# Page gathers limited to four in flight, page weights turned in groups of four, maxima and norm factors in halves, strips added behind the recurrence, and square roots in place of logarithm and exponential

## The diff under test

In block 2: GpSimd waits for page n-4 to land before it starts page n (`IN_FLIGHT`). The maximum over the second half of the scores, the one over the first half having been taken in the loop (`smax0`), and the maximum of both replace the one over all 2049. The page weights are turned in four groups of four pages into four banks: two groups ahead of the first page products, the third ahead of the second products, the fourth ahead of the third; VectorE copies each group. The new token's part goes first. The exponential of the norm factors and the two products on keys and rates are made in halves, which stand behind the copies on VectorE's list. The adding of the strips (line 768) and its add to the new value leave the block; `o4` moves to an address that lives on.

In block 4 the strips are added first: TensorE's 16 passes, then VectorE's add, between the two clearing steps. The norms take a square root on ScalarE and a reciprocal on VectorE in place of logarithm and exponential; a root of a constant ahead of it (`root_set`) loads the table. At the end the squares are taken quarter by quarter behind the adds, the gain of the upper half is multiplied in before the factor is known, and ScalarE makes the upper half of the output while VectorE makes the lower. A tile (`cex`) is placed behind two small ones.

```
@@ page stage
+        IN_FLIGHT = 4
+        def page_landed(eng, n):
+            eng.wait_ge(page_in[n % SLOTS], 16 * (n // SLOTS + 1))
                 for n in range(2 * PAGES):
                     if n >= SLOTS:
                         pool.wait_ge(P.sem, P.at(f"sp{(n - SLOTS) // 8}"))
+                    if n >= IN_FLIGHT:
+                        page_landed(pool, n - IN_FLIGHT)
...
                 pe.wait_ge(V_.sem, V_.at("comb_n"))
-                for n in range(PAGES):
-                    mm = pe.matmul(ps[:, 2, n * HEADS:n * HEADS + HEADS], sc[:, n * PAGE:n * PAGE + PAGE], comb[:, :], start=True, stop=True)
-                mm.then_inc(P.next("ws"), 1)
-                pe.matmul(ps[:, 3, 0:HEADS], C("ones")[0:16, :], comb_n[:, :], start=True, stop=True).then_inc(P.next("wn"), 1)
-                pe.wait_ge(V_.sem, V_.at("ws"))
+                pe.matmul(ps[:, 4, 0:HEADS], C("ones")[0:16, :], comb_n[:, :], start=True, stop=True).then_inc(P.next("wn"), 1)
+                def weights_turned(m):
+                    for n in range(4 * m, 4 * m + 4):
+                        mm = pe.matmul(ps[:, (2, 3, 6, 7)[m], (n - 4 * m) * HEADS:(n - 4 * m) * HEADS + HEADS], sc[:, n * PAGE:n * PAGE + PAGE],
+                                       comb[:, :], start=True, stop=True)
+                    mm.then_inc(P.next(f"ws{m}"), 1)
+                weights_turned(0)
+                weights_turned(1)
                 for m in range(PAGES // 4):
+                    if m in (1, 2):
+                        weights_turned(m + 1)
+                    pe.wait_ge(V_.sem, V_.at(f"ws{m}"))
                     for g in G4:
-                        page_wait(PAGES + 4 * m + g)
+                        page_landed(pe, PAGES + 4 * m + g)
...
-                pe.wait_ge(V_.sem, V_.at("o4"))
-                pe.wait_ge(A.sem, A.at("o4"))
-                for h in range(HEADS):
-                    mm = pe.matmul(ps[:, 5, h:h + 1], o4[:, h * 128:h * 128 + 128], C("strip")[:, h:h + 1], start=True, stop=True)
-                mm.then_inc(P.next("ot"), 1)
...
-                act.activation(nr[:, :, :], nr[:, :, :], ACT.Exp, scale=-0.5).then_inc(A.next("rt"), 1)
+                for s in range(2):
+                    act.activation(nr[:, 4 * s:4 * s + 4, :], nr[:, 4 * s:4 * s + 4, :], ACT.Exp, scale=-0.5).then_inc(A.next(f"rt{s}"), 1)
...
-                    did(dve.reduce_max(scol[r16, 0:1], sc[:, :], AX.X), "smax")
+                    did(dve.reduce_max(scol[r16, 7:8], sc[:, PAST // 2:], AX.X), "smax1")
+                    did(dve.reduce_max(scol[r16, 0:1], scol[r16, 6:8], AX.X), "smax")
...
+                    if step_ == 6:
+                        dve.wait_ge(A.sem, A.at("sc03"))
+                        step(dve.reduce_max(scol[0:16, 6:7], sc[:, 0:PAST // 2], AX.X), "smax0")
                 softmax()
+                dve.wait_ge(P.sem, P.at("wn"))
+                step(dve.tensor_tensor(yf[...], kv_s[...], ps[:, 4, 0:HEADS], ALU.mult), "ov")
                 dve.wait_ge(ws_zeroed, 1)
+                for m in range(4):
+                    dve.wait_ge(P.sem, P.at(f"ws{m}"))
+                    step(dve.tensor_copy(ws[:, 4 * m:4 * m + 4, 0:HEADS], ps[:, (2, 3, 6, 7)[m], 0:4 * HEADS].rearrange("p (a b) -> p a b", a=4)), f"ws{m}")
+                for s in range(2):
+                    dve.wait_ge(A.sem, A.at(f"rt{s}"))
+                    step(dve.tensor_tensor(kk[:, 4 * s:4 * s + 4, :], kk[:, 4 * s:4 * s + 4, :], nr[:, 4 * s:4 * s + 4, :], ALU.mult), f"unit{s}")
+                for s in range(2):
+                    dve.wait_ge(V_.sem, V_.at(f"unit{s}"))
+                    step(dve.tensor_tensor(au[:, 4 * s:4 * s + 4, :], kk[:, 4 * s:4 * s + 4, :], au[:, 4 * s:4 * s + 4, :], ALU.mult), f"rates{s}")
                 dve.wait_ge(P.sem, P.at("pv"))
                 step(dve.tensor_copy(o4[:, 512:1024], ps[:, 1, :]), "o4")
@@ block 4, TensorE's start
+                for h in range(HEADS):
+                    mm = pe.matmul(ps[:, 7, h:h + 1], o4[:, h * 128:h * 128 + 128], C("strip")[:, h:h + 1], start=True, stop=True)
+                mm.then_inc(PD.next("ot"), 1)
@@ block 4, VectorE's start
                 mixed(dve.memset(y_r[:, :, CH:OWN], 0.0), "zy")
+                dve.wait_ge(PD.sem, PD.at("ot"))
+                over = yf[:, HEADS:, CH:CH + 1].rearrange("p a o -> p (a o)")
+                mixed(dve.tensor_tensor(over, ps[:, 7, 0:HEADS], over, ALU.add), "ot")
                 mixed(dve.memset(yf[:, HEADS:, OWN - 1:OWN], 0.0), "zd")
@@ norms, ScalarE
+                def root_set(n):
+                    act.activation(scol[T, 1, 4:5], C("ones")[T, 0:1], ACT.Sqrt).then_inc(AF.next(f"ws{n}"), 1)
+                def root(n):
+                    if n < 3:
+                        root_set(n)
+                    act.wait_ge(VF.sem, VF.at(f"ms{n}"))
+                    act.activation(rs(n), rs(n), ACT.Sqrt).then_inc(AF.next(f"rt{n}"), 1)
...
-                rms(3, q_tok[T, :])
+                root_set(3)
+                for b in B4:
+                    cs = slice(512 * b, 512 * b + 512)
+                    act.wait_ge(VF.sem, VF.at(f"x3_{b}"))
+                    act.activation(q_tok[T, cs], x[T, cs], ACT.Square, accum_out=scol[T, 0, 4 + b:5 + b]).then_inc(AF.next(f"sq3_{b}"), 1)
+                root(3)
+                act.wait_ge(VF.sem, VF.at("pw3"))
+                act.activation(x[T, 1024:], gfin[T, 1024:], ACT.Copy, scale=rs(3)).then_inc(AF.next("y1"), 1)
@@ norms, VectorE (mean_square; the end)
+                        did(dve.reduce_sum(ss(3), scol[T, 0, 4:8], AX.X), "ss3")
+                    did(dve.tensor_scalar(rs(n), ss(n), 1.0 / D, 1e-6, ALU.mult, ALU.add), f"ms{n}")
+                    dve.wait_ge(AF.sem, AF.at(f"rt{n}"))
+                    did(dve.reciprocal(rs(n), rs(n)), f"pw{n}")
...
                 add_to_x(3, NALL)
+                step(dve.tensor_tensor(gfin[T, 1024:], x[T, 1024:], gfin[T, 1024:], ALU.mult), "xg")
                 mean_square(3)
-                for s in range(2):
-                    cs = slice(1024 * s, 1024 * s + 1024)
-                    step(dve.scalar_tensor_tensor(x[T, cs], x[T, cs], rs(3), gfin[T, cs], ALU.mult, ALU.mult), f"y{s}")
+                step(dve.scalar_tensor_tensor(x[T, 0:1024], x[T, 0:1024], rs(3), gfin[T, 0:1024], ALU.mult, ALU.mult), "y0")
```

More of the change, by code:

```diff
@@ L852, in _ @@
                         step(dve.tensor_copy(sc[:, PAST:PAST + 1], ps[0:16, 5, 0:1]), "snew")
+                    if step_ == 6:
+                        dve.wait_ge(A.sem, A.at("sc03"))
+                        step(dve.reduce_max(scol[0:16, 6:7], sc[:, 0:PAST // 2], AX.X), "smax0")
                 softmax()
-                dve.wait_ge(P.sem, P.at("ws"))
+                dve.wait_ge(P.sem, P.at("wn"))
+                step(dve.tensor_tensor(yf[:, HEADS:2 * HEADS, CH:CH + 1].rearrange("p a o -> p (a o)"),
+                                       kv_s[:, HEADS:2 * HEADS, 0:1].rearrange("p a o -> p (a o)"), ps[:, 4, 0:HEADS], ALU.mult), "ov")
@@ L862, in _ @@
-                step(dve.tensor_tensor(au[:, :, :], kk[:, :, :], au[:, :, :], ALU.mult), "rates")
+                for m in range(4):
[4 more added lines that the diff above has]
+                    step(dve.tensor_tensor(kk[:, 4 * s:4 * s + 4, :], kk[:, 4 * s:4 * s + 4, :], nr[:, 4 * s:4 * s + 4, :], ALU.mult), f"unit{s}")
@@ L863, in _ @@
+                for s in range(2):
+                    dve.wait_ge(V_.sem, V_.at(f"unit{s}"))
+                    step(dve.tensor_tensor(au[:, 4 * s:4 * s + 4, :], kk[:, 4 * s:4 * s + 4, :], au[:, 4 * s:4 * s + 4, :], ALU.mult), f"rates{s}")
                 dve.wait_ge(P.sem, P.at("pv"))
                 step(dve.tensor_copy(o4[:, 512:1024], ps[:, 1, :]), "o4")
-                dve.wait_ge(P.sem, P.at("ot"))
-                dve.wait_ge(V_.sem, V_.at("ov"))
-                step(dve.tensor_tensor(yf[:, HEADS:2 * HEADS, CH:CH + 1].rearrange("p a o -> p (a o)"), ps[:, 5, 0:HEADS], ov[:, :], ALU.add), "ys")
@@ L1459, in rms @@
                     act.activation(to, x[T, :], ACT.Square, accum_out=ss(n)).then_inc(AF.next(f"sq{n}"), 1)
-                    act.wait_ge(VF.sem, VF.at(f"ms{n}"))
-                    act.activation(rs(n), rs(n), ACT.Ln).then_inc(AF.next(f"ln{n}"), 1)
-                    act.wait_ge(AF.sem, AF.at(f"ln{n}"))
-                    act.activation(rs(n), rs(n), ACT.Exp, scale=-0.5).then_inc(AF.next(f"rt{n}"), 1)
+                    root(n)
                 act.activation(dec[:, :].unsqueeze(2), cum[:, :, SEQ:SEQ + 1], ACT.Exp, scale=-DECAY).then_inc(AD.next("dec"), 1)
@@ L1532, in _ @@
                         act.wait_ge(VF.sem, VF.at(f"z{n - 2}"))
+                    if n == 0:
+                        act.wait_ge(VF.sem, VF.at("pw2"))
                     act.activation(sg[T, n % 2, :], ps[T, 2 * (n % 2), :], ACT.Sigmoid, scale=rs(2)).then_inc(AF.next(f"sg{n}"), 1)
@@ L1586, in mean_square @@
                 def mean_square(n):
```

(13 more changed lines are left out.)

49 lines of the change are left out of this document (19 added, 30 removed).

## The computation

```
h  = rmsnorm(x) @ w_in                      # RWKV projections r,k,v and low ranks; q,k,v of attention
yr = rwkv7(...)                             # per head and token: S = S*w + (S a) b^T + v k^T ; y = S r
                                            # with kk = k*k_k / |k*k_k| per head, a = -kk, b = kk*sigmoid(...)
o  = softmax_1(q k) v - lam * softmax_2(q k) v   # 8 heads with two maps each; samples: 16 pages of 128
                                            # cached tokens, by a page table, and the new token
x += concat(yr, rmsnorm(o)) @ w_o
x += softmax(rmsnorm(x) @ w_cq @ mk^T) mv @ w_co # 256 memory tokens
x += (silu(h @ w_gate) * (h @ w_up)) @ w_down    # h = rmsnorm(x), hidden width 5632
y  = rmsnorm(x)
```

## Where the time went without the edit

| what | value |
|---|---|
| time, median of 3 runs | 1562.91 us (1562.72 to 1673.97) |
| the profiled execution's own time | 1571.03 us |
| its span (core 0, the slowest) | 1569.2 us |
| spans of cores 0 to 3 | 1569.2, 1562.6, 1563.7, 1564.6 us |
| spans of cores 4 to 7 | 1557.7, 1550.3, 1555.7, 1546.9 us |
| busy: TensorE, its weight loads, VectorE, ScalarE, GpSimd | 92%, 71%, 60%, 46%, 7% |
| mean transfer rate over the span | 199 GB/s |

### Its profile

The page is one execution under the profiler, slowest core; times in us unless marked ns, Lnnn a source line. Parts: engine busy times, 40 slices in busy tenths (PEclk is TensorE's granted clock), DMA queues, the critical chain, the costliest instruction groups (busy, mean ns, idle before and its releaser), DMA issues.

```text
span 1569.2 us, 26861 instructions; the slowest of 8 cores (1546.9 to 1569.2 us)
## 1 busy us (share of the span) xinstructions
PE 1445.4 (92%) x11928; PEld 1114.0 (71%) x11928; DVE 946.0 (60%) x1027; ACT 724.7 (46%) x690; POOL 103.7 (7%) x110
## 2 busy tenths in 40 slices
PE   5899999999998859999899999998989999999996
PEld 4789999999998438888798877764545545554543
DVE  4533432354544557777685656564778878777775
ACT  5432222222221445555464445354576666666664
POOL 0100000000000522324100000000000000000000
PEclk9899999899999769999899999999999999999998
DMA  8144122533231850000278686689999999999992
GB/s 253 69 162 154 68 75 81 121 122 134 108 135 38 284 172 28 3 4 3 69 253 284 246 273 227 211 293 302 318 342 339 336 337 341 336 337 339 340 336 103
DMA packets 52971, 312.97 MB, mean 199 GB/s; under 512 B 7268, under 2 KB 11508, under 8 KB 18678
## 3 DMA queue, kind: packets, MB, share of 16 engines
q1 hardware_dynamic: 48216, 294.47, 55.6%
q0 software_dynamic: 4640, 16.79, 3.2%
HBM read 305.42 MB, written 5.81 MB: 198 GB/s over the span
## 4 chain that ended last, share of the span: by engine, by line
PE 29%; DMA 16%; DVE 3%; ACT 3%; issue 1%; DVEq 0%; ACTq 0%
DMA post_raw<-w 16%; PE ps L1726 9%; PE ps L1916 7%; PE ps L1789 6%; PE ps L1804 5%; DVE post_low L231 2%; ACT post_high L227 1%; PE ps L1874 0%; PE ps L1857 0%; ACT q_tokens L1459 0%; PE ps L1749 0%; ACT L1461 0%; ACT act_hi L1454 0%; PE ps L1825 0%; DVE q_tokens L1674 0%
## 5 line engine op out<-in xcount | busy, mean ns | idle before, releaser
L231 DVE TENSOR_TENSOR post_low<-post_raw,post_high 128x2048 fp32r<-128x2048 f32 x212 | 482.5, 2289 | 131.8 <-ACT post_high L227 131.2
L227 ACT ACTIVATE post_high<-post_raw 128x2048 fp32r<-128x2048 f32 x212 | 404.5, 1916 | 272.6 <-DMA post_raw<-w 159.2
L644 PE MATMUL ps<-h_hi,in_high 128*128 128x256 f32 (+2 forms) x1072 | 220.9, 286 | 16.5 <-DVE h_lo L519 15.5
L231 DVE TENSOR_TENSOR in_low<-in_raw,in_high 128x2048 fp32r<-128x2048 f32 x50 | 114.5, 2292 | 196.4 <-ACT in_high L227 196.4
L644 PE MATMUL ps<-h_hi,in_low 128*128 128x256 f32 (+2 forms) x1072 | 221.3, 287 | 0.0
L644 PE MATMUL ps<-h_lo,in_high 128*128 128x256 f32 (+2 forms) x1072 | 219.8, 286 | 0.0
L227 ACT ACTIVATE in_high<-in_raw 128x2048 fp32r<-128x2048 f32 x50 | 95.7, 1916 | 262.4 <-DMA in_raw<-w 262.4
L644 PEld LDWEIGHTS ps<-h_hi,in_high 128*128 128x128 f32 x1072 | 171.1, 193 | 19.2 <-DVE in_low L231 17.0
L644 PEld LDWEIGHTS ps<-h_hi,in_low 128*128 128x128 f32 x1072 | 168.7, 193 | 6.5 <-issue 6.5
L644 PEld LDWEIGHTS ps<-h_lo,in_high 128*128 128x128 f32 x1072 | 169.0, 193 | 0.0
L1916 PE MATMUL ps<-post_high,act_hi 128*65 128x512 f32 x352 | 99.1, 403 | 17.6 <-DVE post_low L231 13.7
(11 more groups left out here) (313 smaller groups left out, 1958.7 us busy)
## 6 DMA issues: line engine op xcount, KB each, us to landing
post_raw<-w SPq DMA_DIRECT2D x212, 1024.0 KB, 24.9
in_raw<-w SPq DMA_DIRECT2D x50, 1024.0 KB, 4.9
k_v_lora<-xt SPq DMA_DIRECT2D x4, 1028.0 KB, 16.5
mem<-memt SPq DMA_DIRECT2D x1, 2048.0 KB, 10.0
mk_o<-mem_keys SPq DMA_DIRECT2D x1, 2048.0 KB
cached_mem_keys<-mkc SPq DMA_DIRECT2D x1, 2048.0 KB, 15.6
cached_mem_values<-mvc SPq DMA_DIRECT2D x1, 2048.0 KB, 22.6
mv_o<-mem_values SPq DMA_DIRECT2D x1, 2048.0 KB
```

The lines of the kernel that those rows point to most:

```text
L227: act.activation(self.hi_of(i), self.raw_of(i), ACT.Copy).then_inc(self.hi_done, 1)
L231: dve.tensor_tensor(self.lo_of(i), self.raw_of(i), self.hi_of(i).bitcast(f32), ALU.subtract).then_inc(self.lo_done, 1)
L644: mm = pe.matmul(ps[:, 2 * (turn[i] % 2) + s, 0:m], wt[:, k * 128:k * 128 + 128], at[:, k, a:a + m], start=(n == 0), stop=(n == len(steps) ...
```

## On the chip

The kernel now needs 0.53% less time.

The changed kernel takes 1555.01 us (median of 21 runs) and the kernel before 1563.88 us in the same series; the ratio is **0.9947 [0.9931, 0.9962]**, so about 8.3 us less (5.9 to 10.8). That is far inside the 2% taken as the bound of no change, but clear of zero.

A forecast was written before the change was run, and what follows sets the result against it. TensorE was taken to set the pace before about 1030 us, the weight DMA from 1040 to 1530, then the tail. Terms -3.0 - 1.2 + 1.5 + 2.2 = -0.5, gathers 0, gave 1562.4 us; range 1552.5 to 1568.

The forecast's parts named there:

- rival A: First gather burst: its stall on cores 0 to 3 is real and the limit removes it, 7.0 us gained, 1555.4; chance 0.25.
- Gathers (0): Page gathers on GpSimd: four in flight still keep the engines supplied, so the limit changes the time by 0.
- Rival B: Page gathers: four in flight is too few and scores wait for pages, +6 to +9 us, 1570; chance 0.10.
- Tail (-3.0): End of the kernel: quartered squares, no table loads in the chain and halved last products save 3.0 us.
- Norm (-1.2): Norm between the projections: one table load and root free ScalarE earlier, 1.2 us saved, bounds -1.4 and 0.
- Page stage (+1.5): Page stage: weight copies ahead of VectorE's scaling and turns behind page products cost 1.5 us, within -1.1 to +2.1.
- Rival C: Page stage: the clock rises after the first products, so -1.1 replaces +1.5, 1559.8; counted within the forecast's 0.60 chance.
- Strips (+2.2): Strips opening block 4: their matmuls and add delay the step's keys, nothing hides it, 2.2 us lost, bounds +1.1 and +2.9.

The follow-up runs named there:

- experiment 1: The limit of four gathers in flight alone, added to the kernel before: 1555.4 us, ratio 0.9954 to the kernel before.
- 2: The changed kernel with the limit on gathers taken out: 1561.81 us, ratio 1.0011 to the kernel before.
- 3: The kernel before with the square roots, quartered squares and halved last product alone, no limit: 1559.4 us, ratio 0.9979 to the kernel before.
- 4: The kernel before with the limit of four, the square roots and the new tail; old page stage and strips: 1550.08 us, ratio 0.9929.
- 11: The changed kernel with the limit of four on the sixteen key pages alone, value pages unlimited: 1555.94 us, ratio 0.9979 to the kernel before.
- 9: The changed kernel with two gathers in flight in place of four: 1577.11 us, ratio 1.0102 to the kernel before.
- 6: The changed kernel with the strips' products and add moved to the start of block 3: 1551.65 us, ratio 0.9935 to the kernel before.
- 8: The changed kernel with eight gathers in flight in place of four: 1562.61 us, ratio 1.0013 to the kernel before.
- 10: The changed kernel with six gathers in flight in place of four: 1562.21 us, ratio 1.0011 to the kernel before.
- 12: The changed kernel without the limit, a weight-tile clearing behind each of the first sixteen gathers to space them: 1557.95 us, ratio 0.9978 to the kernel before.

## Review

### Why the prediction was right or wrong

The time lies in the range, near its lower end; the forecast of 1562.4 us missed it, and rival A (1555.4 us, chance 0.25) named both the cause and the time.

- **Gathers (0): the step that failed.** The limit brought 7.2 us by itself (experiment 1), and nothing of the gain was left without it (2). Rival A's price of 7.0, taken from the two dies of one trace, fits. That its time is met within half a microsecond is in part luck: the limit is worth 7.2 us on the kernel before, 7.8 between experiments 3 and 4, and 10.0 between experiment 2 and the changed kernel, on different chips. Three reasons spoke against A in the prediction. "The second burst has as many pages in flight": it has eight at a time behind each round, which indeed does no harm (11), but that said nothing of the first, where eight and six do. "Core 4 queues as deep without it": one die of the two is spared, on every chip tried. "The profiled execution is longer by about the stall": the runs of the kernel before on the chips of the experiments have the same gap between dies (2), so the stall was in the ordinary runs too. The excess of 8 us lay elsewhere for the most part: from x1 to the last add that execution was 5.6 us longer than experiment 1's, whose program is the same there.
- **Rival B** did not come about at four: up to the maximum, the changed kernel needs 42.4 us and the undisturbed die of the kernel before 41.6. Its mechanism is real, at a limit of two (9). The prediction's 5.5 us for the least landing was core 4's; on core 7 of the same trace the first page landed after 4.1. By the Trainium skill ("DMA: Bandwidth & Descriptors", section "Anatomy of one DMA") a page would take an estimated 3.2 us. No page in any trace here landed in under 3.9.
- **Tail (-3.0):** measured -3.1 (from the last add to the end 11.0 us became 7.9), with all steps in the order foreseen.
- **Norm (-1.2):** 1.5 us at ScalarE for n = 1, a little past the bound of 1.4, since dummy root and root overlap to 0.2 together. Whether it reached the end can't be told from these runs: norms and tail together gave 3.3 (-0.2 to 6.7). The reload for the exponentials fell into ScalarE's idle time and cost nothing (ScalarE in order of time):

```profile
1061.29 1.28 ACT L1517 ACT_TABLE_LOAD   x1
1063.61 0.47 ACT L1517 ACTIVATE cross_exps<-ps,token_cols 65x256 f32<-65x256 f32 x1 [1.04 <-DVE token_cols L1715]
```

  It ended 1.04 us before the first exponential could start. By the 2.66 us of the Trainium skill ("ScalarE: Activation LUTs", section "What ACT_TABLE_LOAD costs") it would have been 0.3 late; the trace shows 1.28.
- **Page stage (+1.5):** +1.7 on the mean, with the mechanism foreseen: the copies stand ahead of the scaling. Both cases of the prediction occur, core by core: 26.0 and 26.8 us on two cores, 28.5 to 30.0 on six, against 26.5 to 27.5 before. The clock parts them: on the two it rose 6 and 8 us behind the first turns of the page weights, on the six 12 to 18. Core 0 and core 7, each in its page products (columns as in the earlier trace rows; the granted clock is the third number from the right):

```profile
555.00:559.00 4.00, 4.00 (x23) 1.86 (x22) 0.19 (x1) 0.66 (x1) 0.00 (x0) 0.50 0.59 184
559.00:563.00 4.00, 4.00 (x40) 1.77 (x36) 2.31 (x2) 0.00 (x0) 0.00 (x0) 0.97 0.00 0
```

```profile
545.00:549.00 4.00, 4.00 (x25) 1.41 (x24) 0.19 (x1) 3.99 (x3) 1.67 (x2) 0.66 0.94 336
549.00:553.00 4.00, 4.00 (x38) 1.91 (x42) 1.11 (x3) 0.72 (x1) 0.20 (x1) 1.00 0.72 259
```

  On core 7 it rose in the first products, at about 547.7, 6 us behind the first turns (541.5); on core 0 only at about 559.2, 12 us behind (547.4). Rival C is thus not a case for the kernel but for a core, and how many cores have it is the luck of the execution. In the profiled executions of the seven kernels with this page stage (the changed one, experiments 2, 6, 8 and 10 to 12) the clock rose 6.1 to 7.9 us behind the first turns on 30 cores of 56, whose stretch is 26.0 to 26.9 us, 11.6 to 12.9 behind on 24 (28.5 to 29.3), and 18 behind on two (30). On the mean of the seven the stretch is 27.6 us, against 26.8 in the four kernels with the old page stage: +0.8, so the profile's +1.7 is on the high side.
- **Strips (+2.2): undersized.** They cost 1.5 us up to the keys and 1.5 behind them, 3.0 together, a little over the upper bound of 2.9; undoing them gave back 2.0 and 1.1 (6). The first part is the wait that the prediction named; the second is for the most part TensorE's clock, lower than before in the block's first products (3.64 us where the earlier trace rows has 2.81, and on the mean of the cores 3.65 against 2.41).

The sum without the gathers, with what was measured (-3.1, -1.5, +1.7, +3.0), is +0.1, or -0.8 with the page stage's +0.8, against the prediction's -0.5; the kernel without the limit took 1.7 us more than before (-0.9 to 4.4). So the other steps nearly cancel, as foreseen, and the whole gain is the one thing priced at nothing.

### What to carry to other kernels

Where engines on some cores wait on nothing that the trace names while the same cores of another die don't, price the gap from the comparison of the dies and give it a good chance of being real, rather than putting it down to the one execution. It is worth trying a few limits on a burst of indirect gathers: here four was the best of those tried, with a cliff on both sides (with two the kernel is 16 us slower than the kernel before, with six nothing of the gain is left). And short work that must wait belongs where its engine already waits: the same strips cost 3.0 us at the head of a busy block and nothing that shows at the head of one whose first operands are late.

### What the runs showed of the hardware

- A burst of gathers of which the first six or more follow one another about every 1.25 us delays the releases between engines, on all or three of the four cores of one die and never on the other: first scores 25 to 35 us after the first gather, against 16 to 21 on all other cores of the kernels with four or more in flight. It is there without a limit and at eight and six, and not at four, nor when the gathers are 1.65 us apart. Which die it is went with the chip.
- Without a limit the stalled cores mostly keep this pace to the end (1.21 to 1.25 us), while on the spared cores single gaps grow to 1.4 to 2.2 us from about the seventh gather on. Which of the two is cause and which effect isn't shown.
- What holds the releases up, and why on one die, stays open. Every run whose time is given here carries records of its cores, so none shows whether the stall would be there without them.
- With fewer gathers in flight each lands sooner: 8.5 us without a limit, 6.0 with four, 5.0 with two (medians, core 0, key and value pages together, as far as the trace tells their landing; on core 4, where nearly all are told, 9.1 without a limit and 6.2 with four).
- TensorE's clock after a pause rose at quite different times on cores that ran the same list (6 to 8, 12 to 13 or 18 us behind the first turns of the page weights, and on no core between; seven executions), and by its level the same 16 products took 3.64 or 1.97 us.
